# The opening of a transformer kernel: order of loads, small numbers and the start of a state-space scan

**Profile.** One profiled execution on the slowest core, in us unless ns is written; L12 is line 12 of the kernel. 1 busy time (PEld: TensorE's weight loads), 2 busy tenths in 40 slices (PEclk: granted clock), 3 DMA queues, 4 the chain that ended last, 5 costly groups with the idle time before them and its releaser, 6 DMA issues.

```text
span 3698.5 us, 47996 instructions
## 1 busy us (share of the span) xinstructions
PE 3568.9 (96%) x20133; PEld 3073.8 (83%) x20133; DVE 2235.5 (60%) x2908; ACT 1684.4 (46%) x2272; POOL 232.4 (6%) x236
## 2 busy tenths in 40 slices
PE   7888999999999999999999999999989999999999
PEld 7767788998987887888888888888878888888887
DVE  6997644655656655666555555565656665555554
ACT  4444434655645433455444434444434544344443
POOL 3662000000010020000000000000000000000000
PEclk9989999999999999999999999999999999999999
DMA  8334566555555664446666666566424466666664
GB/s 216 100 100 159 153 190 168 144 150 147 137 192 151 190 161 137 148 151 179 193 191 185 187 192 190 184 181 183 132 96 137 140 190 178 198 188 187 193 183 148
DMA packets 859480, 613.12 MB, mean 166 GB/s; under 512 B 10403, under 2 KB 752402, under 8 KB 858241
## 3 DMA queue, kind: packets, MB, share of 16 engines
q1 hardware_dynamic: 857168, 602.24, 55.9%
q0 software_dynamic: 2096, 7.81, 0.8%
HBM read 607.85 MB, written 2.16 MB: 165 GB/s over the span
## 4 chain that ended last, share of the span: by engine, by line
PE 86%; DVE 7%; ACT 3%; POOL 2%; issue 1%; SPq 0%; DMA 0%; DVEq 0%; ACTq 0%
PE acc L996 28%; PE acc L1011 28%; PE acc L1013 14%; PE acc L1027 9%; DVE wL L2186 2%; PE psC L1209 2%; PE psA L1178 1%; ACT wH L1538 1%; PE psA L1154 1%; DVE arena L2621 1%; PE psB L1192 1%; POOL arena L815 1%; PE psA L1313 0%; ACT arena L1510 0%; POOL mem_v L801 0%
## 5 line engine op out<-in xcount | busy, mean ns | idle before, releaser
L2186 DVE TENSOR_TENSOR wL<-ring,wH 128x1024 fp32r<-128x1024 f32 x1128 | 1369.9, 1238 | 845.5 <-ACT wH L1538 840.8
L1538 ACT CAST wH<-ring 128x1024 fp32r<-128x1024 f32 x1128 | 1161.6, 1050 | 995.1 <-PE acc L1013 484.2
L1011 PE MATMUL acc<-act,wH 128*128 128x512 f32 x4480 | 1589.0, 400 | 2.9 <-DVE wL L2186 1.6
L1013 PE MATMUL acc<-act,wL 128*128 128x256 f32 x4480 | 1253.4, 280 | 0.0
L1011 PEld LDWEIGHTS acc<-act,wH 128*128 128x128 f32 x4480 | 841.7, 188 | 211.7 <-issue 2.9
L1013 PEld LDWEIGHTS acc<-act,wL 128*128 128x128 f32 x4480 | 845.4, 189 | 2.7 <-issue 1.9
L1027 PE MATMUL acc<-act,wH 128*128 128x256 f32 x2560 | 482.3, 290 | 9.6 <-DVE wL L2186 9.5
L1027 PEld LDWEIGHTS acc<-act,wH 128*128 128x128 f32 x2560 | 409.0, 195 | 14.5 <-DVE wL L2186 11.7
L996 PE MATMUL acc<-wH,act 128*128 128x512 f32 x1152 | 369.9, 398 | 8.5 <-DVE act L2178 7.7
L996 PE MATMUL acc<-wH,hidH 128*128 128x512 f32 x960 | 367.5, 392 | 1.7 <-DVE outL L2170 1.7
L1027 PE MATMUL acc<-act,wL 128*128 128x256 f32 x1280 | 366.2, 286 | 0.0
(11 more groups left out here) (357 smaller groups left out, 2810.2 us busy)
## 6 DMA issues: line engine op xcount, KB each, us to landing
ring<-in_w_ffn_in SPq DMA_DIRECT2D x176, 1024.0 KB, 5.8
ring<-in_w_ffn_out SPq DMA_DIRECT2D x88, 1024.0 KB, 5.2
ring<-in_b_w_in SPq DMA_DIRECT2D x64, 1024.0 KB, 6.5
ring<-in_w_in_ab SPq DMA_DIRECT2D x56, 1024.0 KB, 5.6
ring<-in_w_in_c SPq DMA_DIRECT2D x48, 1024.0 KB, 5.8
ring<-in_kv_w SPq DMA_DIRECT2D x24, 1024.0 KB, 6.0
ring<-in_a_w_in SPq DMA_DIRECT2D x16, 1024.0 KB, 8.1
ring<-in_w_xkv SPq DMA_DIRECT2D x16, 1024.0 KB, 5.3
```

The costliest lines, as they stand in the source:

```text
L1011: pe.matmul(bank.rearrange("p (h t) -> p h t", h=2), high[:, t, :], act2[:, t, :, :], start=t == 0, stop=False)
L1013: ins = pe.matmul(bank[:, T:2 * T], low[:, t, :], xH[:, t, :], start=False, stop=t == ph.kt - 1)
L1538: act.copy(wH[:, split_slot, cols], ring[:, slot, cols]).then_inc(h_made, 1)
L2186: dve.tensor_tensor(wL[:, split_slot, cols], ring[:, slot, cols], wH[:, split_slot, cols].bitcast(F32), ALU.subtract).then_inc(l_made, 1)
```

**Timings so far.**

| | before |
|---|---|
| median of 3 runs | 3701.41 us (3696.76 to 3701.49) |
| profiled execution, its own time | 3700.23 us |
| span of its trace | 3698.5 us |
| TensorE busy | 3568.9 us (96%) |
| VectorE busy | 2235.5 us (60%) |
| ScalarE busy | 1684.4 us (46%) |
| GpSimd busy | 232.4 us (6%) |

**Computes.**

```python
def s5_mixer(x, w_in, lam_re, lam_im, log_dt, b_re, b_im, c_re, c_im, d_skip, w_glu, b_glu, w_out):
    u, z = jnp.split(x @ w_in, 2, axis=-1)               # 256 x 2048 @ 2048 x 2048
    dt = jnp.exp(log_dt)[:, None]
    mag = jnp.exp(lr * dt)
    ar, ai = mag * jnp.cos(li * dt), mag * jnp.sin(li * dt)
    ...                                                  # cr, ci, bbar_r, bbar_i: small numbers
    bu_r = jnp.einsum('lbgc,gpc->lbgp', ug, bbar_r)      # ug: u in groups of 16
    bu_i = jnp.einsum('lbgc,gpc->lbgp', ug, bbar_i)
    _, _, h_r, h_i = lax.associative_scan(...)           # along the 256 positions
    ...                                                  # y from c_re, c_im, h; then gelu and a gate with z
    return (y * jax.nn.silu(z)) @ w_out

# second block, for each of two layers
m = rms_norm(mem, norm_mem_g[i]); kv = m @ w_kv
```

**Modification.** x is loaded ahead of the first weight block, in two halves with a block behind each. ScalarE's queue issues 17 of the 29 constant loads, SyncE's the other 12; GpSimd issues the loads of B and C once x has landed. TensorE transposes the constants before the first block instead of behind it. The u blocks become a list of which four run before the scan and four at the head of `items`, with S5_FILL taking one more block beside each of the half-tiles 1, 3, 5 and 7. The drain of u and the memory's sums of squares and row scaling go from VectorE to ScalarE, and the numbers for later layers go behind the scan.

```diff
-        S5_FILL = [1] * 29 + [0, 1, 0]
+        S5_FILL = [1, 1, 1, 2, 1, 1, 1, 2, 1, 1, 1, 2, 1, 1, 1, 2] + [1] * 13 + [0, 1, 0]
+        U_FIRST = 4
+        ACT_ROWS = 17
...
 @block.sync
-            fetch(at.src(0, 0, 0), at.kt, at.block(0, 0) % SLOTS, 0, 0)
             for k in range(2):
...
                 sp.dma_start(xtok[:, :, cols], ...).then_inc(x_landed[k], 16)
-            for dst, src in rows:
+                fetch(at.src(0, 0, k), at.kt, k, k, k)
+            for dst, src in rows[ACT_ROWS:]:
                 sp.dma_start(dst, src).then_inc(consts_landed, 16)
-            for n in range(1, SLOTS):
+            for n in range(2, SLOTS):
                 fetch(at.src(0, n // 2, n % 2), at.kt, n, n, n)
...
 @block.gpsimd      (loads of B, C and the bias table, from the masks' head to behind the masks)
+            pool.wait_ge(x_landed[1], 16)
...
             pool.wait_ge(s5_frac0, 1)
             phase(0)
-            phase(1)
+            pool.wait_ge(b_landed, 64)
+            pool.tensor_scalar(c_raw[:, 1, :], c_raw[:, 1, :], -1.0, None, ALU.mult).then_inc(c_signed, 1)
+            pool.wait_ge(c_signed, 1)
             pool.wait_ge(bbar_ready, 1)
             widen(0)
+            phase(1)
             widen(1)
...
 @block.tensor
             turn(TURN_X, xtok)
-            blocks = block_steps(s5_u, TURN_X)
-            next(blocks)
             pe.wait_ge(consts_landed, 16 * N_CONST)
             pe.wait_ge(s5_dt, 1)
...
+            u_blocks = block_steps(s5_u, TURN_X)
+            next(u_blocks)
+            next(u_blocks)
+            pe.wait_ge(cols_copied, 3)
+            for _ in range(U_FIRST - 2):
+                next(u_blocks)
...
             def s5_inputs(q):
+                await_chunk(pe, s5_u, i // 2)
...
-            items = join(block_steps(s5_z), ...
+            items = join(u_blocks, block_steps(s5_z), ...
...
 @block.scalar
+            for dst, src in rows[0:ACT_ROWS]:
+                act.dma_start(dst, src).then_inc(consts_landed, 16)
...
+                act.wait_ge(cols_copied, 1)
+                act.activation(ssm[:, 0, :], colsA[:, A_DT:A_DT + 32], ACT.Exp).then_inc(step_sizes, 1)
...
+                for m in range(MT):
...
+                    act.activation(zT5..., hs[:, m, :], ACT.Square, accum_out=row_sums[:, m, 0:1])
...
+                        act.activation(hs[:, m, cols], hs[:, m, cols], ACT.Identity, scale=rstd[:, m:m + 1])
...
+                for _ in block_steps(s5_u, lambda i, c, src: act.activation(
+                        uT[:, bass.ds(i * 4 + 2 * c, 2), :], src, ACT.Identity)):
+                    next(numbers, None)
+                    yield
...
 @block.vector
-                dve.wait_ge(mem_landed, 16)
-                row_stats(hs, 0)
...
-                row_stats(hs, 1)
-                chain.settle()
-                mean_of_squares(False)
...
-            for _ in keep_steps(s5_u, uT):
-                next(numbers, None)
-            for _ in numbers:
-                pass
+            u_blocks = u_steps()
+            for _ in range(U_FIRST):
+                next(u_blocks)
...
             split(S_GLU)
+            later_numbers()
             residual(s5_out, ALPHA)
```

More of the change, by code:

```diff
@@ L301, in program @@
         ldt_landed, b_landed, ln_landed = sem("ldt_landed"), sem("b_landed"), sem("ln_landed")
+        step_sizes, mem_squares = sem("s5_step_sizes"), sem("mem_squares_summed")
         pad_landed, pad_stored, bias_landed = sem("pad_landed"), sem("pad_stored"), sem("bias_landed")
@@ L731, in _ @@
                                pattern=[[-1, P]], channel_multiplier=1).then_inc(ident_made, 1)
[L732 to L737, removed]
             for at in (GRID - 1, 3 * GRID - 1):
@@ L742, in _ @@
                 chain.settle()
-            pool.dma_start(rpb_pad[:, GRID - WIN_C:GRID - WIN_C + RPB_C],
-                           a["na_rpb_2"][0].rearrange("h r c -> (h r) c")).then_inc(pad_landed, 16)
             chain.add(pool.affine_select(out=cmp_mask[:, :, :], in_=cmp_mask[:, :, :], compare_op=ALU.is_ge,
@@ L786, in _ @@
             pool.engine_nop().then_inc(masks_made, 1)
[L787 to L793, removed]
+            pool.wait_ge(x_landed[1], 16)
+            for k, name in enumerate(("a_b_re", "a_b_im")):
+                pool.dma_start(b_raw[:, k, :].rearrange("p (j c) -> p j c", c=GROUP),
+                               a[name][0].rearrange("(j h) q c -> (h q) j c", h=2)).then_inc(b_landed, 16)
+            for k, name in enumerate(("a_c_re", "a_c_im")):
+                pool.dma_start(c_raw[:, k, :].rearrange("p (f q) -> p f q", q=STATES),
+                               a[name][0].rearrange("(f g) c q -> (g c) f q", f=8)).then_inc(b_landed, 16)
+            pool.dma_start(rpb_pad[:, GRID - WIN_C:GRID - WIN_C + RPB_C],
+                           a["na_rpb_2"][0].rearrange("h r c -> (h r) c")).then_inc(pad_landed, 16)
             def widen(i):
@@ L825, in _ @@
             phase(0)
-            phase(1)
+            pool.wait_ge(b_landed, 64)
+            pool.tensor_scalar(c_raw[:, 1, :], c_raw[:, 1, :], -1.0, None, ALU.mult).then_inc(c_signed, 1)
+            pool.wait_ge(c_signed, 1)
             pool.wait_ge(bbar_ready, 1)
             widen(0)
+            phase(1)
             widen(1)
+            pool.wait_ge(pad_landed, 16)
+            pool.dma_start(rpb_dram, rpb_pad[:, :]).then_inc(pad_stored, 16)
             for q in range(2, HALVES):
@@ L1217, in _ @@
             turn(TURN_X, xtok)
-            blocks = block_steps(s5_u, TURN_X)
-            next(blocks)
             pe.wait_ge(consts_landed, 16 * N_CONST)
             pe.wait_ge(s5_dt, 1)
[L1222 to L1230, removed]
-                pass
+            second = acc[:, 2 * s5_u.pair(1), :]
+            pe.transpose(second[:, 0:P], rowsA[:, :], ident[:, :])
+            pe.transpose(second[:, P:2 * P], rowsB[:, :], ident[:, :])
+            pe.transpose(second[:, 2 * P:3 * P], rowsC[:, :], ident[:, :]).then_inc(cols_turned, 1)
+            u_blocks = block_steps(s5_u, TURN_X)
[4 more added lines that the diff above has]
+                next(u_blocks)
             def s5_turn(i):
@@ L1285, in mem_turn @@
                 yield from turn_steps(TURN_MEM[l], hs, RMS_MEM)
-            items = join(block_steps(s5_z), *(join(mem_turn(l), block_steps(kv_mem[l][0], TURN_MEM[l]),
+            items = join(u_blocks, block_steps(s5_z), *(join(mem_turn(l), block_steps(kv_mem[l][0], TURN_MEM[l]),
                                                    block_steps(kv_mem[l][1])) for l in range(DEPTH)))
-            pe.wait_ge(cols_copied, 3)
             s5_turn(0)
             next(items)
-            pe.wait_ge(lam_exp, 1)
             s5_inputs(0)
@@ L1319, in _ @@
             dense(kv[0])
+            pe.wait_ge(lam_prod, 1)
+            pe.wait_ge(masks_made, 1)
+            pe.matmul(psC[:, 0:2], mean_of[:, :], lam[:, 0:2], start=True, stop=True).then_inc(lam_sum, 1)
             pe.wait_ge(gate_l, 1)
@@ L1326, in _ @@
             pe.wait_ge(cmp_hid_ready, 2)
+            pe.wait_ge(lam_exp, 1)
             pe.matmul(psC[:, 0:KVH * NCMP], w2[:, 0, :], cmp_hid[:, 0, :], start=True, stop=True)\
@@ L1475, in root_of_mean_square @@
                     .then_inc(root_ready, 1)
[L1477 to L1484, removed]
             def turn_out(call, gain=None):
@@ L1720, in attend @@
                         act.copy(probT[0:w, n % 2, 0:size], psB[0:w, 0:size]).then_inc(probT_ready, 1)
+            for dst, src in rows[0:ACT_ROWS]:
+                act.dma_start(dst, src).then_inc(consts_landed, 16)
             act.wait_ge(ident_made, 1)
+            chain.add(act.activation(mark[:, 0:1], consts[:, 3:4], ACT.Exp))
+            turns = turn_steps(TURN_X)
+            next(turns)
+            next(turns)
             split_at(0)
-            turn_out(TURN_X)
+            for _ in turns:
+                pass
             def small_numbers():
                 act.wait_ge(cols_turned, 1)
[L1729 to L1736, removed]
-                chain.settle()
-                act.activation(decay[:, 2, :], decay[:, 2, :], ACT.Ln, bias=consts[:, 3:4]).then_inc(lg_ln, 1)
-                chain.add(act.activation(ssm[:, 0, :], colsA[:, A_DT:A_DT + 32], ACT.Exp))
-                chain.settle()
+                second = acc[:, 2 * s5_u.pair(1), :]
+                act.copy(colsA[:, :], second[:, 0:P]).then_inc(cols_copied, 1)
+                act.wait_ge(cols_copied, 1)
+                act.activation(ssm[:, 0, :], colsA[:, A_DT:A_DT + 32], ACT.Exp).then_inc(step_sizes, 1)
+                act.copy(colsB[:, :], second[:, P:2 * P]).then_inc(cols_copied, 1)
+                act.copy(colsC[:, :], second[:, 2 * P:3 * P]).then_inc(cols_copied, 1)
                 yield
@@ L1744, in small_numbers @@
                 act.activation(ssm[:, 1, :], ssm[:, 1, :], ACT.Exp).then_inc(s5_exp, 1)
-                yield
                 act.wait_ge(s5_frac0, 1)
```

(84 more changed lines are left out.)

**Forecast.** In the first 320 us VectorE was taken as nearly full in the scan, and TensorE as setting the pace of pairs with a displaced block. 31 - 16 - 1, about 14 to 16 us off, gave 3685 us, range 3674 to 3698.

**Effect.** About level: a run takes 0.31% less time than it did.

Over eight runs of each, the changed kernel took 3687.61 us (3683.25 to 3691.57) and the kernel before 3697.89 us (3692.69 to 3701.53). The ratio is 0.9969, 95% interval 0.9960 to 0.9978: faster by 0.31%, some 11.5 us by the ratio (the medians lie 10.3 us apart). The profiled execution after took 3685.15 us, its span is 3683.4 us.

What follows compares the result with a forecast made beforehand.

Steps and rivals of the forecast that it cites:

- Scan start: Opening: five blocks instead of nine ahead of the scan's first multiply, so it starts at about 57 us, some 31 earlier.
- First block at about 26 us: Opening: TensorE waits for all constants, last used by VectorE at 25.25 us, then three transposes, before its first block.
- the memory's row statistics, moved to ScalarE: Opening: they lie inside the stretch already counted in the earlier scan start, so no gain was added for them.
- Give-back in the scan: Scan: four displaced blocks, one in each of four pairs of half-tiles, cost four us more a pair, 16 in all.
- TensorE sets this pace: Scan pairs with an extra block: TensorE needs 33 us (five blocks 30.2, scan products 3), VectorE 31.4.
- About 1 us behind the scan: Behind the scan: the small numbers moved there cost perhaps 1 us.
- The other side: Opening and scan: constants late, scan only 22 us earlier, displaced blocks cost 24, table switches 1 to 2: 3704 us.

**Why the prediction came out near, and which steps failed.**

The main cause of the 11.5 us: the opening became denser. With all eight u blocks back ahead of the scan and the rest of the change kept, the scan still ended 10.1 of the 13.6 us earlier (307.2 against 317.3 us before and 303.7 after), and the kernel's ratio was 0.9977 (0.9967 to 0.9987) against 0.9969 (0.9960 to 0.9978). Running four of the eight u blocks beside the scan, the part on which the forecast rests, brought the other 3.5 us at the scan's end and 2.6 at the addition to the residual behind it, in one trace of each; the totals do not show it.

That the time came within 2.6 us of the forecast 3685 is in part luck. The forecast's own sum, 31 us gained, 16 given back and 1 paid behind the scan, is 14 us; 16 were taken off 3701.41. The gain was 11.5 us, and the kernel before came out 3.5 us lower itself, at 3697.89. Within the sum, a start 1 us better than forecast met a give-back 2.3 us larger.

- **Scan start, forecast about 57 us, 31 us earlier: measured 56.62, 32.0 earlier.** The size holds. The reason given, that only five blocks stand ahead, covers 22.9 us of it. That they follow each other without a gap was assumed. The other 9.1 us were there with all eight blocks ahead: they ran in one piece of 47.6 us from 24.34 us, where the kernel before took from 23.2 to 78.6 us, and its scan began 10.0 us behind the last of them against 7.6 with them in one piece.
- **First block at about 26 us: measured 24.59.** It waits for the last constant, as forecast. Putting the order of all loads back cost 2.0 us at the scan's start and its end in the trace; the ratio, 0.9970, does not show it. The Trainium skill, DMA: Bandwidth & Descriptors, section "Issuing engines are not separate DMA queues", says that transfers issued by several engines share the same 16 DMA engines and that splitting the issue saves only issue time on the sequencer. The trace agrees as far as it goes: with 17 of 29 constants issued from ScalarE's queue by 6.9 us, the last one still let TensorE start at 23.69 us, against 25.07 with all on one queue and x and the blocks in their old order.
- **That the memory's row statistics, moved to ScalarE, add nothing to the earlier start of the scan: this step failed in part.** Moved back to VectorE together with half of the row scaling, in the kernel with all u blocks ahead of the scan, they made the scan start 1.6 us later, take 2.2 us longer and end 3.8 us later. So part of their worth lies behind the scan's start. The ratio went from 0.9977 to 0.9989, with intervals that overlap, and beside four displaced blocks it was not tried.
- **Give-back in the scan, forecast 16 us at 33 us a pair of half-tiles: measured 18.3 us, all in the first eight half-tiles.** The term was 2.3 us too small. The four pairs took 38.0, 32.0, 33.0 and 32.3 us, 33.8 on average, where the kernel before took 29.2.
- **That TensorE sets this pace, with five blocks of 6.03 us and 3 us of scan products in each pair: the mechanism failed.** TensorE was busy for 36.5, 30.7, 23.7 and 31.0 us in the four pairs, so only the first is full. The pairs do not hold five blocks each, nor four before, as some steps of the list only transpose the memory: by their matmuls 15 blocks of this form ran beside the eight half-tiles instead of 20, and 11 before instead of 16. In the third pair TensorE stood idle for 9.3 us, for 8.3 of them because the memory's transposes waited for VectorE.
- **What sets the pace is shown in part.** With 176 matmuls left out beside these eight half-tiles their 135.3 us fell by 1.9, and TensorE's waits for VectorE's low parts grew from 2.8 to 11.6 us. With 10.9 us of VectorE's work left out they fell by 3.7, and VectorE's waits for ScalarE's sines grew from 12.5 to 17.8 us. With both left out they fell by 9.5. VectorE's busy time there rose from 113.7 us (all u blocks ahead of the scan) to 120.4, its idle time from 2.9 to 14.8, of which 12.5 are waits for sines against 1.7. Giving the sines an earlier place on ScalarE changed 0.4 us. So TensorE and VectorE, busy for 90% and 89% of this time, hold one chain in turn; which share each has is open, because the granted clock moved with TensorE's load.
- **About 1 us behind the scan, for the small numbers moved there: not shown.** From the last write to the residual the changed kernel took 0.8 us longer than the kernel before, but over all kernels tried here this part varied from 49.5 to 51.4 us, and with the same numbers moved and all u blocks ahead of the scan it took 49.6, as before.
- **The other side**, constants landing late, a scan begun only 22 us earlier and every displaced block at its full 6.03 us: the constants did not land late, yet for the displaced blocks alone it was near, 22.9 us earlier and 19.4 back. The denser opening kept the sum away from it.

What made the opening denser is known in parts. Read at the end of the scan, 3.8 us are the memory's statistics and scaling, 2.0 us the loads (undone in the changed kernel), 2.4 us the numbers for later layers (moved alone in the kernel before, ratio 0.9995, so not told from nothing in the total). Some 2 of the 10.1 us have no run, and since the three were measured on three different kernels, they need not add up. Read on TensorE, the eight blocks took 55.2 us before and 47.8 with the rest of the change, from the first matmul to the work behind the eighth; moving the late numbers alone brought them to 51.9, and with the memory's statistics put back they took 47.6, so the statistics act behind these blocks and not between them. With the loads put back TensorE stood still for 1.75 and 0.30 us ahead of two blocks. The clock did not close the blocks up: between 20 and 30 us it was lower with all u blocks ahead (0.62) than before (0.83). What remains of the change there is that the scan's own small numbers begin before the first block and that ScalarE instead of VectorE takes u out of TensorE's accumulators. Neither was tried alone.

The Trainium skill, Perfetto Trace Analysis, section "Optimization Strategy", says that where the most-contended engine changes between parts of a kernel, interleaving the parts may help besides work within each. The traces agree in sign, by 3.5 us at the scan's end, and show the price: 22.9 us gained ahead, 19.4 paid in the scan.

**What to carry to other kernels.**

Work moved out of an opening into a full stretch can be paid there almost in full, as here with 19.4 of 22.9 us: price it by the longer stretch, not by one engine's busy time, and count what a list of steps really holds. When two engines are each busy for some 90% of a stretch and wait for each other's results, leave out work on both before concluding that neither matters. To see what a change of several parts is worth, first put back the part on which the forecast rests.

**What the runs showed of the hardware.**

Less matmul work did not bring proportionally less busy time. With 176 of 959 matmuls left out beside the scan's first eight half-tiles, TensorE's busy time fell from 121.8 to 110.0 us, not by the 18% that the count says, and the granted clock over them was 0.88 instead of 0.96. One fall can be followed in that kernel, by a row of TensorE and windows around it (length; busy PE, PEld, DVE, ACT, POOL; granted clock, DMA):

```profile
68.59 0.58 PE L1030 MATMUL acc<-act,wH 128*128 128x256 f32 x1 [3.10 <-DVE wL L2195]
...
60.00:65.00 5.00, 5.00 (x43) 4.62 (x43) 4.96 (x8) 4.96 (x7) 0.00 (x0) 1.00 0.50 138
65.00:68.00 3.00, 0.49 (x5) 0.28 (x3) 2.93 (x5) 2.98 (x4) 0.50 (x1) 0.97 0.89 256
68.00:74.00 6.00, 5.41 (x25) 5.42 (x26) 5.14 (x7) 4.23 (x6) 5.83 (x4) 0.50 0.51 145
75.00:80.00 5.00, 5.00 (x42) 3.49 (x41) 5.00 (x6) 2.48 (x3) 0.85 (x1) 1.00 0.12 28
```

TensorE stood idle for 3.10 us, waiting for a low part from VectorE, and from 68 to 74 us the granted clock was 0.50, the lower of its two levels (1.2 GHz instead of 2.4). In the changed kernel TensorE was busy throughout 60 to 74 us and the clock was 1.00. The total of idle time does not order the clock: with all u blocks ahead of the scan TensorE was idle for 16.4 of 116.6 us at 0.96, in the changed kernel for 13.4 of 135.3 at the same 0.96. With VectorE relieved as well, the clock was 0.93.
